# One side tile of modulation weights loaded ahead of two tiles of the weight ring, and used one step earlier

## The edit

Tile 9 is loaded into `SIDE` directly behind tile 8, which places its two loads, each with its wait for a half of the dots on tile 8, ahead of entries 9 and 10 of the ring (tile 5 of the modulation, then the first tile of the hyena projection). On VectorE the dots on tile 9 move ahead of `context_out(3)`. No work is added or taken away.

```diff
@@ -1752,8 +1752,8 @@
             filter_normalise()
             modulation_dots(8)
             modulation_dots(5)
+            modulation_dots(9)
             context_out(3)
-            modulation_dots(9)
             dve.wait_ge(s("mod_dots"), dots_done(DOT_ORDER[-1]))
 
@@ -2528,10 +2528,8 @@
                     load(CB, condition.rearrange("p k -> (p k)").unsqueeze(0).broadcast_to([P, D]), "condition_in")
                     side(6)
                 if n == ring_dots[4] + 1:
-                    for t in (7, 8):
+                    for t in (7, 8, 9):
                         side(t)
-                if n == ring_dots[5] + 1:
-                    side(9)
                 if n == first_up:
```

## The program it belongs to

```python
s_lat = jax.nn.silu(c)
sh1, sc1, g1, sh2, sc2, g2 = jnp.split((s_lat @ w_mod[i] + b_mod[i])[:, None, :], 6, axis=-1)
h = modulate(rms_norm(x, norm1_g[i]), sh1, sc1)
hc = modulate(rms_norm(ctx, norm1_g[i]), csh1, csc1)
qa, ka, va, hy, qd, kd, vd = jnp.split(h @ w_in, IN_SPLITS, axis=-1)
qa_c, ka_c, va_c, hy_c, qd_c, kd_c, vd_c = jnp.split(hc @ w_in, IN_SPLITS, axis=-1)
...
x = x + g1 * y
h = modulate(rms_norm(x, norm2_g[i]), sh2, sc2)
x = x + g2 * conv_glu(h, w_up[i], ffn_conv_w[i], ffn_conv_b[i], w_down[i])
```

## Baseline

| | us |
|---|---|
| median of 3 runs | 2138.64 (2138.62 to 2138.93) |
| the profiled execution's own time | 2138.62 |
| its span in the trace | 2136.3 |
| TensorE busy | 2107.2 (99%) |
| VectorE busy | 1263.2 (59%) |
| ScalarE busy | 483.8 (23%) |
| mean granted TensorE clock | 0.998 |

### One profiled run, no edit

How to read it: one execution, slowest core, us unless ns; L and a number is a source line. 1 busy time by engine, 2 the same in 40 slices (tenths; PEclk the granted TensorE clock), 3 DMA queues, 4 the chain that set the end, 5 groups by cost and what they waited for, 6 DMA issues and landing times.

```text
span 2136.3 us, 32111 instructions
## 1 busy us (share of the span) xinstructions
PE 2107.2 (99%) x13206; PEld 1902.6 (89%) x13206; DVE 1263.2 (59%) x2556; ACT 483.8 (23%) x1112; POOL 546.9 (26%) x434
## 2 busy tenths in 40 slices
PE   9998999999999999999999999999999999999999
PEld 6476888886688999999999998578999999999998
DVE  3866312116536897889544445654798889644444
ACT  4115300002421234443000002341224444100000
POOL 0000000000000275454333341000065454433332
PEclk9999999999999999999999999999999999999999
DMA  9640334344333699999999996324499999999996
GB/s 389 274 151 36 138 118 177 128 162 163 138 138 119 252 382 393 389 387 392 409 409 409 405 409 261 133 99 158 158 371 384 383 385 408 398 409 409 408 409 272
DMA packets 113259, 609.46 MB, mean 285 GB/s; under 512 B 10201, under 2 KB 11737, under 8 KB 94682
## 3 DMA queue, kind: packets, MB, share of 16 engines
q1 hardware_dynamic: 57402, 403.78, 48.8%
q0 software_dynamic: 55424, 201.55, 23.9%
q10 hardware_dynamic: 288, 2.10, 0.3%
HBM read 606.23 MB, written 1.15 MB: 284 GB/s over the span
## 4 chain that ended last, share of the span: by engine, by line
PE 92%; DMA 5%; DVE 1%; ACT 1%; issue 0%; SPq 0%; ACTq 0%; DVEq 0%
PE psum L444 90%; DMA arena<-in_peer_v 4%; PE psum L504 2%; DMA arena<-in_w_mod 1%; DVE arena L1778 0%; DMA XT<-in_x 0%; DVE arena L1790 0%; PE psum L564 0%; ACT arena L1118 0%; DVE rstd L2357 0%; ACT HT L1282 0%; ACT arena L1152 0%; DVE rstd L1646 0%; DVE arena L2100 0%; ACT arena L1402 0%
## 5 line engine op out<-in xcount | busy, mean ns | idle before, releaser
L444 PE MATMUL psum<-arena 128*128 128x160 f32 (+5 forms) x6386 | 975.2, 314 | 10.3 <-DMA arena<-in_peer_v 4.1
L444 PEld LDWEIGHTS psum<-arena 128*128 128x128 f32 (+1 forms) x6386 | 900.6, 190 | 67.0 <-issue 27.6
L444 PE MATMUL psum<-HT,arena 128*128 128x160 f32 (+1 forms) x5472 | 871.6, 319 | 4.0 <-ACT HT L1282 3.5
L444 PEld LDWEIGHTS psum<-HT,arena 128*128 128x128 f32 x5472 | 819.7, 190 | 41.5 <-issue 6.0
L2293 DVE SCALAR_TENSOR_TENSOR arena<-arena,small 128x1024 f32<-128x1024 f32 x180 | 231.4, 1285 | 295.0 <-DMA arena<-in_peer_v,small 294.6
L2430 POOL DMA_INDIRECT arena<-in_peer_u,small x192 | 246.5, 1284 | 267.3 <-DVE small L2244 171.6
L2430 POOL DMA_INDIRECT arena<-in_peer_v,small x192 | 216.2, 1126 | 360.5 <-PE psum L444 257.6
L2441 POOL TENSOR_TENSOR arena<-arena 128x512 f32<-128x512 f32 x12 | 15.4, 1286 | 726.1 <-ACT arena L1314 725.8
L2244 DVE CUSTOM_DVE_ANT_0 arena<-arena 128x1024 f32<-128x1024 f32 x168 | 198.7, 1222 | 0.8 <-DVE arena L2268 0.6
L444 PE MATMUL psum<-arena,HT 128*128 128x384 f32 (+3 forms) x544 | 194.8, 515 | 0.5 <-DVE HT L1914 0.5
L444 PEld LDWEIGHTS psum<-arena,HT 128*128 128x128 f32 x544 | 103.6, 193 | 82.2 <-issue 34.1
(11 more groups left out here) (256 smaller groups left out, 1108.8 us busy)
## 6 DMA issues: line engine op xcount, KB each, us to landing
arena<-in_peer_ut SPq DMA_DIRECT2D x64, 2048.0 KB, 10.1
arena<-in_peer_v SPq DMA_DIRECT2D x64, 2048.0 KB, 17.2
arena<-in_w_in SPq DMA_DIRECT2D x16, 1536.0 KB, 6.2
arena<-in_w_up SPq DMA_DIRECT2D x11, 2048.0 KB, 8.1
arena<-in_peer_wq SPq DMA_DIRECT2D x8, 2048.0 KB, 7.2
arena<-in_w_mod SPq DMA_DIRECT2D x6, 2048.0 KB, 13.8
arena<-in_w_out SPq DMA_DIRECT2D x6, 2048.0 KB, 7.3
arena<-in_w_down SPq DMA_DIRECT2D x11, 1024.0 KB, 4.8
```

What stands on the lines that cost most here:

```text
L444: return pe.matmul(o, a, b, start=start, stop=stop, skip_group_check=True)
```

## Expected

TensorE was taken as the bound where the change acts; its 7.5 us wait for the PSUM bank was added whole to 2138.6, giving 2146.1 us, range 2143.6 to 2149.0.

## Timing with the edit

New time over old: 1.0051, so slower.

| | before | changed |
|---|---|---|
| median, us | 2138.78 (2138.36 to 2140.62, 6 runs) | 2149.79 (2146.52 to 2154.52, 6 runs) |
| ratio | | 1.0051, 95% interval 1.0035 to 1.0068 |
| the profiled execution's own time, us | 2138.62 | 2147.06 |
| its span, us | 2136.3 | 2145.1 |
| mean granted TensorE clock | 0.998 | 0.997 |

The changed kernel is slower, by 11.0 us in the medians and by 8.8 us in the two profiled spans. The timeline of the changed kernel, first SyncE's DMA issues (start, length, engine, line), answers to the earlier trace rows; the DMA view, from 102 to 106 us, answers to the earlier trace rows.

What follows compares the result with a forecast made beforehand.

Steps and rivals of the forecast that it cites:

- Tile 9's loads go out no earlier than before: SyncE's load queue: tile 9's two loads still wait for tile 8's dots, at 102.38 and about 104.8 us.
- Tile 5 lands at about 116.3: Weight ring: tile 5 is issued at about 105.1 us, lands 11.2 us later; its dots start 11.6 us late.
- The rival of a landing within 6 us of the issue: Tile 5's load lands sooner and attention-stage waits absorb part: about 2140.5 us; chance given for same time 0.07.
- TensorE waits 7.5 us for the copy that frees its PSUM bank: Start of the hyena projection: TensorE stands from 119.25 us to about 126.7, when projection 3's context copy ends.
- VectorE's later reduction moves by about 6 us and stays hidden: VectorE's reduction at 122.47 us moves by about 6 us, claimed to stay within its slack behind TensorE.
- only about 3 us in hand: VectorE's reduction: the slack of 3 us or so that it was said to have behind TensorE.
- Later waits of TensorE for VectorE, in the attention stage, could take up a part: Attention stage: together with an early tile 5, these waits absorb part of the rest, giving about 2140.5 us.
- the sum 2138.6 + 7.5 = 2146.1: Whole kernel: all later work hangs on TensorE, so its 7.5 us wait stays in the time, 2146.1 us.
- the clock term: TensorE after the wait: if the granted clock falls, some us are added; no size given.

Runs made afterwards that it cites:

- the repeat: The changed kernel as it stands, measured again beside the kernel before: 2149.06 us (6 runs) against 2140.26, ratio 1.0045 (1.0031 to 1.0059).

## Afterwards

### Why the prediction was right in its path and too low in its time

The main cause of the slower time: one in-order queue issues all weight loads, and the change puts two loads that must wait for VectorE's dots on tile 8 ahead of the load of tile 5. Tile 5 is issued at 104.95 us instead of 88.62 and lands 10.6 us later. VectorE stands for 11.04 us, does the dots on tiles 5 and 9, and only then empties the PSUM bank that TensorE's next projection needs. TensorE waits 6.91 us, its granted clock falls to 0.50, and the following 48 matmuls (96 records in the trace) take 22.99 us instead of 20.88. Together 9.0 us, and the profiled span grew by 8.8 (2136.3 to 2145.1).

- **Tile 9's loads go out no earlier than before, since they wait for the dots on tile 8: right.** 102.17 us against 102.38. What the reordering moved was the load behind them.
- **Tile 5 lands at about 116.3, read off the earlier sequence of the same loads: right within 0.7 us.** Its dots started at 115.60. A stretch of the trace in which the same loads follow each other at the same distances was a good price list. The rival of a landing within 6 us of the issue did not come: it took 10.6.
- **TensorE waits 7.5 us for the copy that frees its PSUM bank: right.** 6.91 us in one execution and 7.8 in another. It is the PSUM bank: with the copy placed ahead of tile 5's dots VectorE still stood for 9.11 us, but TensorE did not wait, the profiled span was 2136.6 us and the ratio 1.0012 (0.9998 to 1.0025). With the loads reordered alone TensorE waited 1.68 us and the ratio was 1.0011 (1.0000 to 1.0021); with VectorE's order alone there was no wait and the ratio was 1.0001 (0.9989 to 1.0012). The full loss needs both parts: the order of the loads makes tile 5 late, the order on VectorE puts 4.8 us more of dots in front of the copy.
- **A second late load was not in the prediction.** The change also moved back the load behind tile 5, the first weight tile of the hyena projection, from 89.10 to 105.43 us. It landed at 119.2, just when TensorE had finished the spectra (126.09 - 6.91 = 119.18). The longer wait for the bank covered it. In the repeat it landed at about 119.95 with TensorE done at 119.03, so without the wait for the bank that execution would have waited some 0.9 us for weights (an estimate).
- **VectorE's later reduction moves by about 6 us and stays hidden: right, but not for the reason given.** The prediction set these 6 us against only about 3 us in hand, which doesn't add up. The reduction moved by 5.6 us (122.47 to 128.03) and TensorE's next group by 8.95, so it came no closer to holding anything up, and no matmul behind the projection waited for it.
- **Later waits of TensorE for VectorE, in the attention stage, could take up a part: they did not.** They come to 4.3 us in five waits in both kernels, and from the group after the projection to the end of the span it is 1996.3 us before and 1996.2 changed.
- **The step that failed: the sum 2138.6 + 7.5 = 2146.1, in which the clock after the wait stood at nothing.** The prediction named the clock only as something that might add some us. It does add: at 0.50 for about 4 us, 22.99 - 20.88 = 2.1 us. When the wait was filled with 8 matmuls that nobody reads, the clock stayed at 1.00, the projection took 20.88 us, and the kernel was 6.0 us slower than the one before (ratio 1.0025, 1.0016 to 1.0034) instead of 8.8 to 11.0. The kernel before has no wait of 7 us to read this from: between 190 and 265 us, where TensorE waits for VectorE again and again, no wait lasts 2 us and the clock stays at 1.00. But it does show a fall: at 558 us its clock is at 0.50, and 16 matmul records took 7.12 us, against 5.43 where another execution kept the clock at 1.00. That is 1.7 us more, near the 2.1 us measured here. At 558 us a wait for VectorE that follows takes it up; behind the hyena projection nothing does: the next group starts 8.95 us later, which is the wait and the slow stretch together. The Trainium skill, "TensorE: Matmul & The Clock Gate", section "What's actually happening", says that the array's clock is gated between 1.2 and 2.4 GHz by how busy TensorE has been, and that idling brings the lower one. The trace agrees: 0.50 after the idle 6.9 us, 1.00 when they were filled. By that rule the clock belonged in the sum. Idling is not the only way to the lower clock here: at 558 us it was at 0.50 with TensorE busy all along, behind 3 us of matmuls on 6 partitions.
- **The range, 2143.6 to 2149.0, missed the median of 2149.79, and the clock term alone does not explain that.** With the clock's 2.1 us and the measured wait the sum is 2138.8 + 9.0 = 2147.8, inside the range; the profiled execution took 2147.06. The other 2 us lie in the uncertainty of six runs: the ratio's interval, 1.0035 to 1.0068, stands for 7.5 to 14.5 us, and over all 23 recorded executions of the changed kernel the median is 2148.76. The start of the sum was low too. It came from three runs at 2138.6; 23 later runs of the same kernel gave 2140.26 (2137.12 to 2146.13) and 22 on another chip 2139.92, and 2140.3 + 9.0 = 2149.3 is close to the 2149.06 that the changed kernel took beside them. The executions differ in their mean clock: of the six timed ones of the changed kernel the two at 0.997 had spans of 2144.5 and 2145.4 us, those at 0.993 and 0.994 had 2152.7 and 2150.4. In the traces of other variants the clock fell between 20 and 40 us, far ahead of the change, and the work from there on came 1.0 to 2.8 us later; the profiled executions of the two kernels compared have no such fall. That falls of this kind make up the last 2 us is argued and not isolated by a run: the slowest executions have no trace.

### What to carry to other kernels

A load that waits for a consumer must not be put into an in-order issue queue ahead of loads that need not wait: its own start does not move, everything behind it does, here tile 5 and the first weights of the next projection. Before moving work on an engine with slack, ask which buffer its next instruction frees; here a 0.6 us copy behind two blocks of dots held up the engine that bounds the kernel. And price a new wait on TensorE twice, once for its length and once for the matmuls that may run at the lower clock after it (none here after 1.68 us, 2 us after 6.91 and 7.8); if the wait can't be avoided, filling it with matmuls into a free bank saves that second part, here 2.1 of 9.0 us. A base of three runs can be 1.5 us low in a kernel that spreads by 9; take more before setting a narrow range on it.

### What the runs showed of the hardware

- After TensorE stood for 1.68 us its clock stayed at 1.00; after 6.91 and 7.8 us it was at 0.50 and came back about 4 us after work began again, at a cost of 2.1 and 2.0 us.
- The clock also fell to 0.50 while TensorE was busy all along, behind 3 us of matmuls on 6 partitions (558 us of the kernel before). It made the 16 matmul records there 1.7 us longer and the next group 0.06 us later, as a wait for VectorE took up the rest. The same fall is missing in four of the eight profiled executions.
- One float32 matmul of 512 columns appears as two records of about 0.43 us and takes 0.87 to 0.88 us (15 of them took 13.04 us, 8 took 7.03). The Trainium skill, "FP8 and Floating Point Precision", section "TensorE Precision Notes", gives four passes through the array for true float32; as an estimate that is 4 x 512 / 2.4 GHz = 0.85 us, and the trace agrees within 4%.
- The same kernel's executions on one chip differed by up to 9 us in 2140 (2137.12 to 2146.13) and their mean granted clock between 0.995 and 1.000.
